# A two-layer decoder trunk on eight cores: the residual stream turned channel-major

## The chip, the cores and the metric

The kernel runs on the 8 cores of one Trainium2 chip. Each core computes one of the 8 sequences of the batch, with the same program and no talk between cores. The metric is the device time of the slowest core, in microseconds.

## The reference

Each sequence has 2048 tokens of 1024 channels (f32). Two layers follow each other, each a mixer and a SwiGLU FFN with a hidden width of 2816, each behind an RMSNorm and added to the residual stream h; a last RMSNorm gives the output.

- Norm: `y = x * rsqrt(mean(x*x) + 1e-6) * w`, over the 1024 channels of a token.
- Layer 0: one projection to seven parts. Three of 512 channels make a short causal convolution of width 3 (`b * conv(c * a)`). Four make a gated linear recurrence (HGRN2) with 4 heads and a state of 128 x 128 per head. Both halves are joined and go through one output projection of 1024 x 1024 (called mix_out below).
- Layer 1: multi-scale retention with 4 heads (keys of 256, values of 512), rotary phases on q and k, a normalization per head, a gate, and an output projection of 2048 x 1024 (ret_out).
- FFN: `h + (silu(hn @ Wg) * (hn @ Wu)) @ Wd` (the projections gate_up and down).

## The kernel before

**Order of work.** `program_steps` (L196) yields one list of steps, and each of the five engines walks through it and issues its own part of each step. So every engine executes strictly in the order of this list, and waits on semaphores for the others. There is no planner: where a step stands in the list is where all its parts stand in each engine's queue.

**Data.** h lies token-major in SBUF, `h[128 tokens, 16 tiles, 1024 channels]` in f32. The projections contract over channels, so they need the normalized stream channel-major: `hnT[128 channels, 8 blocks, 2048 tokens]` in bf16. The weights come as 116 tiles of 512 KB (in bf16) through a ring of 12, issued by GpSimd (POOL) as soon as the step "used" names their forerunner.

**A norm**, per tile of 128 tokens, has three steps (class `Norm`, L173): "ms", the square of 1024 channels on ACT with the sum as accumulator (L771); "scale", mean, epsilon and power -0.5 on POOL (L1142, L1144) and the multiplied tile xn, in bf16, on POOL (L1166; for the first four tiles on DVE, L921); "flip", eight transposes on TensorE by the identity (L563), and the eviction into hnT with the norm's weight on DVE (L913). These steps are spread between the matmuls of the stage ahead, with a lag of one and three tiles.

**Stages.** At the start x arrives in 16 tiles, 4 groups of 512 tokens; conv units of 3 x 8 matmuls follow (a, c, b), 16 in all, and with the last eight of them the first four q and f projections. The recurrence is a loop of 18 steps i: the state work of tile i-1 ("rec"), q and f of one head of a later group ("proj", until i = 11), the gate and V of tile i, the scores of tile i, and the output projection of tile i-2 (two halves of 512 channels, 8 matmuls each). The jobs of q and f pass through ACT (Silu L799, Tanh L803, Ln L810, Exp L816 and L817), a scan on DVE (L951) and a subtraction on POOL (L1175); the scores are masked on DVE (L977, L978) before TensorE uses them (L643). Y goes from token-major to channel-major by a transposing DMA (L1250), as in retention (L1266).

The FFN has four groups of hidden channels; a gate_up unit is 2 x 8 matmuls of 512 tokens, with Silu on ACT (L847) and the product on DVE (L1020); down adds 128 tokens by 512 channels to h (DVE, L882). In the first hidden group the units go by token group (two units each), so that FFN work can start before all tiles are normalized; the two units of group 0 are issued while the mixer ends. Retention is a loop of 67 steps over 4 heads by 16 tiles, with rotary projections into a ring of three q and k buffers ahead of it, and ret_out three tiles behind. The last norm writes 512 KB per tile of 128 tokens to DRAM (L1125, L1274).

All matmul groups pass through one helper, `project` (L558), so its line stands for nearly all of TensorE's work.

## Time and profile before

| | us |
|---|---|
| median of the 2 runs shown | 1855.88 (1831.28 and 1880.47) |
| the profiled execution | 1852.2 |
| its span, core 4 | 1850.6 |
| spans of the eight cores | 1813.4 to 1850.6 |
| busy on core 4: TensorE (PE) | 1775.0 |
| DVE | 916.8 |
| POOL | 630.6 |
| ACT | 484.0 |

The profile shows one execution, on its slowest core. The profiled execution's own time is 1.6 us more than its span. PE is TensorE, PEld its weight loads, DVE VectorE, ACT ScalarE, POOL GpSimd. Busy times of matmuls overlap, so a busy TensorE need not be at its peak. The granted clock is given as a share of 2.4 GHz.

### The profile page before, as it was taken

Reading aid. Unit: us, or ns where it says so; the run is one execution under the profiler, and the core shown is the slowest. Engines: PE = TensorE matmul, PEld = TensorE weight load, DVE = VectorE, ACT = ScalarE, POOL = GpSimd, SP = SyncE. Lnnn points to the kernel's source line nnn. Section 1 sums busy time; section 2 is a strip of 40 time slices with the busy share of each in tenths; the row PEclk is TensorE's granted clock in tenths of the full one; section 3 lists DMA queues with packets and bytes.
Section 4 is the critical chain, followed back from the end, with each engine's and each line's share of the span. In section 5 each row is a group of like instructions: output and inputs, shape, how many; then the busy total and the mean of one; then the engine's idle time right before and its main releaser. Section 6 shows DMA issues by size and latency. Waiting matters only on the chain.

```text
span 1850.6 us, 27249 instructions; the slowest of 8 cores (1813.4 to 1850.6 us)
## 1 busy us (share of the span) xinstructions
PE 1775.0 (96%) x8686; PEld 836.5 (45%) x8860; DVE 916.8 (50%) x1611; ACT 484.0 (26%) x874; POOL 630.6 (34%) x816
## 2 busy tenths in 40 slices
PE   4898999989999999999999999999989999999998
PEld 2343455534444444444444444444444444444443
DVE  4544466626234343266666666666752523324228
ACT  3345677410110101122222222223331011010113
POOL 4302455610000000047677667677871000000002
PEclk9887799999999999999999999999999999999999
DMA  8612003251222222212025125223242212121004
GB/s 238 107 23 37 10 10 58 37 98 24 52 46 41 41 45 36 45 24 46 18 41 89 18 40 89 41 38 63 41 72 46 46 28 41 35 46 23 1 1 182
DMA packets 67273, 93.42 MB, mean 50 GB/s; under 512 B 46400, under 2 KB 46656, under 8 KB 67136
## 3 DMA queue, kind: packets, MB, share of 16 engines
q0 software_dynamic: 16704, 60.82, 19.7%
q1 hardware_dynamic: 50144, 30.76, 6.7%
q8 instruction: 76, 1.25, 0.3%
q14 instruction: 61, 0.50, 0.1%
q10 hardware_dynamic: 288, 0.10, 0.0%
HBM read 133.60 MB, written 8.39 MB: 77 GB/s over the span
## 4 chain that ended last, share of the span: by engine, by line
PE 89%; issue 3%; POOL 3%; DMA 2%; DVE 2%; ACT 1%; POOLq 0%; DVEq 0%; ACTq 0%; SPq 0%
PE pm L558 83%; PE pm L730 1%; PE pm L735 1%; DMA arena<-arena 1%; PE pm L563 1%; DMA h<-x 1%; POOL xn L1166 1%; PE pm L726 1%; DVE h L882 1%; POOL nst L1144 0%; PE pm L628 0%; DMA wring<-wtiles 0%; ACT junk L771 0%; PE pm L717 0%; POOL arena L1235 0%
## 5 line engine op out<-in xcount | busy, mean ns | idle before, releaser
L558 PE MATMUL pm<-hnT,wring 128*128 128x512 bf16 x3883 | 892.5, 387 | 12.3 <-DVE hnT L913 5.2
L558 PEld LDWEIGHTS pm<-hnT,wring 128*128 128x128 bf16 x3968 | 393.5, 100 | 488.8 <-issue 78.4
L558 PE MATMUL pm<-wring,arena 128*128 128x512 bf16 x2126 | 495.6, 382 | 16.6 <-DMA arena<-arena 11.1
L882 DVE TENSOR_TENSOR h<-pm,h 128x512 f32<-128x512 f32 x416 | 286.2, 689 | 226.0 <-PE pm L558 216.6
L1020 DVE TENSOR_TENSOR arena<-pm,arena 128x512 bf16<-128x512 f32 x176 | 121.7, 692 | 455.2 <-PE pm L558 449.8
L558 PEld LDWEIGHTS pm<-wring,arena 128*128 128x128 bf16 x2176 | 212.2, 98 | 269.5 <-issue 23.5
L1135 POOL DMA_DIRECT2D wring<-wtiles x116 | 64.8, 562 | 714.1 <-PE pm L558 676.8
L558 PE MATMUL pm<-wring,hnT 128*128 128x512 bf16 x1249 | 299.1, 383 | 1.7
L847 ACT ACTIVATE arena<-pm 128x512 f32<-128x512 f32 x176 | 104.9, 597 | 736.1 <-PE pm L558 736.1
L558 PEld LDWEIGHTS pm<-wring,hnT 128*128 128x128 bf16 x1280 | 122.9, 99 | 136.2 <-issue 12.3
L771 ACT ACTIVATE junk<-h 128x1024 bf16<-128x1024 f32 x80 | 84.3, 1054 | 115.7 <-DVE h L882 99.5
L859 ACT ACTIVATE arena<-pm 128x512 bf16<-128x512 f32 x64 | 38.2, 597 | 287.4 <-PE pm L558 270.4
L913 DVE TENSOR_TENSOR hnT<-pm,cpk 128x1024 bf16<-128x1024 bf16 x64 | 77.5, 1217 | 22.7 <-PE pm L563 22.5
L1230 POOL TENSOR_TENSOR arena<-arena 128x512 bf16<-128x512 f32 x64 | 81.4, 1271 | 8.7 <-ACT arena L867 4.8
L1235 POOL TENSOR_TENSOR arena<-arena 128x512 f32<-128x512 f32 x64 | 81.2, 1268 | 0.5 <-ACT arena L874 0.5
L1142 POOL TENSOR_SCALAR nst<-nst 128x1 f32<-128x1 f32 x80 | 15.4, 193 | 189.0 <-ACT junk L771 184.7
L1112 DVE SCALAR_TENSOR_TENSOR arena<-arena,pm 128x512 f32<-128x512 f32 x112 | 72.0, 684 | 2.2 <-issue 0.8
L1166 POOL TENSOR_SCALAR xn<-h,nst 128x1024 bf16<-128x1024 f32 x60 | 67.2, 1120 | 14.5 <-POOL nst L1144 14.5
L563 PE MATMUL pm<-ident,xn 128*128 128x128 bf16 x512 | 41.6, 229 | 28.3 <-DVE xn L921 15.2
L1223 POOL TENSOR_SCALAR arena<-arena 128x1024 bf16<-128x1024 f32 x60 | 62.6, 1043 | 16.4 <-DVE arena L1112 14.4
L867 ACT ACTIVATE arena<-pm,arena 128x512 f32<-128x512 f32 x64 | 49.7, 777 | 51.6 <-POOL arena L1220 51.6
L1218 POOL TENSOR_TENSOR arena<-arena,nst 128x1 f32<-128x1 f32 x64 | 35.3, 551 | 70.8 <-DVE arena L1100 70.8
(107 smaller groups left out, 1172.7 us busy)
## 6 DMA issues: line engine op xcount, KB each, us to landing
wring<-wtiles POOLq DMA_DIRECT2D x116, 512.0 KB, 7.3
h<-x SPq DMA_DIRECT2D x16, 512.0 KB, 12.2
out<-arena SPq DMA_DIRECT2D x16, 512.0 KB, 2.6
arena<-arena SPq DMA_TRANSPOSE x80, 2.4
xn<-positions SPq DMA_DIRECT2D x4, 256.0 KB, 6.1
arena<-ret_norm_w SPq DMA_DIRECT2D x4, 256.0 KB, 7.5
arena<-norm_final_w SPq DMA_DIRECT2D x1, 512.0 KB, 9.0
smask<-c_smask SPq DMA_DIRECT2D x1, 256.0 KB, 17.1
```

Of the source, the lines that this page charges most:

```text
L558: mm = eng.matmul(out, lhsT=lhs[i], rhs=rhs[i], start=i == 0, stop=i == n - 1)
L771: sq = eng.activation(out=junk[:], in_=h[:, t, :], func=AF.Square, scale=1.0, accum_out=nst[:, t:t + 1])
L847: si = eng.activation(out=sgt[i2], in_=bk.of("ffg", l, gi, c, g)[:, 0:GS], func=AF.Silu, scale=1.0)
L882: bk.release(eng.tensor_tensor(out=hs, in0=bk.of(*use)[:, :], in1=hs, op=ALU.add), *use)
L913: to = eng.tensor_tensor(out=hnT[:, :, t * 128:(t + 1) * 128], in0=pt, in1=nw[p].unsqueeze(2).to_broadcast([128, KD, 128]), op=ALU.mult)
L1020: up = eng.tensor_tensor(out=aT[:, c, g * GS:(g + 1) * GS], in0=bk.of(*use)[:, 0:GS], in1=sgt[i2], op=ALU.mult)
L1112: up = eng.scalar_tensor_tensor(out=Ur[:, a, :], in0=Ur[:, a, :], scalar=gC, in1=pkv[:, :], op0=ALU.mult, op1=ALU.add)
L1135: w_in[issued % NS].mark(eng.dma_start(out=ring[:, issued % NS, :], in_=dr["wtiles"][issued]), by=16)
L1166: xn_ok.mark(eng.tensor_scalar(out=xn[t % NXN][:], in0=h[:, t, :], scalar1=nst[:, 32 + t:33 + t], scalar2=1.0, op0=ALU.mult, op1=ALU.mult) ...
L1223: stb_ok.mark(eng.tensor_scalar(out=stb[n % 2], in0=Ur[:, :, :], scalar1=gC, scalar2=1.0, op0=ALU.mult, op1=ALU.mult), n)
L1230: ys_ok.mark(eng.tensor_tensor(out=y_sb[n % 2], in0=y1, in1=gsb[n % 2], op=ALU.mult), n)
L1235: gs_ok.mark(eng.tensor_tensor(out=gsb[n % 2], in0=gsb[n % 2], in1=rnw[n // T % 2], op=ALU.mult), n)
```

## The change

The residual stream is kept channel-major, `h[128 channels, 8 blocks, 2048 tokens]`; x is handed over in that layout and the output is written in it. With it change:

- **The norms.** The steps ms, scale and flip go, and with them the tiles xn, the transposes and the evictions. A norm now works on groups of 512 tokens (in the last norm the last 512 are two groups of 256) and eight blocks k of 128 channels. "sq": ACT squares a block into bf16 (in the very first group DVE takes the odd blocks). "sum": POOL adds the eight squares to one bf16 tile (two of four blocks before retention and in the last norm), through a ring of two square buffers. "stat": TensorE multiplies that tile by a 128 x 128 matrix of ones, which gives the sum over all channels in every row. In the first norm and the last group no POOL sum is made, but eight matmuls ("part"). "root": ACT takes Ln and then Exp with a factor of -0.5. "hn": DVE multiplies h, the norm's weight and the root into hnT, one block at a time; POOL takes three of eight blocks in the first norm and two in the last.
- **The output projections** mix_out, ret_out and down take the weights as the stationary and 512 tokens as the moving operand, per block k of 128 channels, so they need all four tiles of a token group: mix_out and ret_out run in later steps, two blocks a step, and the last group's eight blocks come in the last step of the loop.
- **Where the norm's steps stand.** Finished groups are put into a queue `later`, and two or three of its steps are taken at a fixed place of each following step: after "log" in the recurrence, after ret_qk in retention, after each gate_up in the FFN, after each block of down. Ahead of a gate_up that needs a group, what is left of the group is taken at once (`until`).
- The q and k ring is two deep instead of three, rotary runs five instead of six parts ahead; y's transposed tiles are kept per group of 512; the convolution mask is uint8 and the masks of retention are made from the causal mask. The FFN uses seven PSUM banks instead of six. The output leaves in 40 pieces instead of 16.

The core of the diff:

```diff
-    h = sbt("h", [128, T, D], F32)
+    h = sbt("h", [128, KD, SL], F32)
 ...
+    def norm_group(p, g):
+        if p == EV:
+            for k in range(KD):
+                yield ("part", p, g, k)
+        else:
+            yield ("stat", p, g)
+        yield ("root", p, g)
+        for k in range(KD):
+            yield ("hn", p, g, k)
+
+    def until(p, g):
+        while ("hn", p, g, KD - 1) in later:
+            yield later.popleft()
+
+    def gate_up(l, p, gi, li, jp, ci, g):
+        yield from until(p, g)
         yield ("gate_up", l, gi, li * 2 + ci, jp, ci, g, count["gate_up"] % 2)
         count["gate_up"] += 1
+        if later:
+            yield from some(2)
 ...
     for u in range(NU):
+        if u != 1:
+            yield ("conv", u)
+        if u in (0, 1):
+            yield ("taps", u)
+        if u in (1, 2, 4):
+            g = {1: 1, 2: 2, 4: 3}[u]
+            if u > 1:
+                yield ("taps", u)
+            for k in range(KD):
+                yield ("sq", EV, g, k)
+            yield from norm_group(EV, g)
 ...
     for i in range(T + 2):
         j = i + TPG
+        G_, part = (i - 5) // 4, (i - 5) % 4
+        mix = [(G_, 2 * part), (G_, 2 * part + 1)] if i >= 5 else []
 ...
         yield from job("log", j)
+        if i <= T:
+            yield from some(2 if later and later[0][0] == "stat" else 3)
         if i < T:
             yield ("V", i)
         if i == T + 1:
             for ci in range(2):
+                yield from gate_up(0, F0, 0, 0, 0, ci, 0)
+            mix = [(G_, k) for k in range(KD)]
 ...
+        for n, m in enumerate(mix):
+            yield ("mix_out",) + m
+            yield ("sq", F0) + m
+            if n == 0:
+                yield from job("exp", j)
 ...
+        if mix and mix[-1][1] == KD - 1:
+            later.extend(norm_group(F0, G_))
 ...
+    def before_retention(g, k):
+        yield ("sq", RT, g, k)
+        if k == 1:
+            yield from some(2)
+        elif k > 1:
+            yield from some(2 if k > 5 else 1)
 ...
     for n in range(NT + 3):
+        G_, part = (n - 6) // 4, (n - 6) % 4
+        out = [(G_, 2 * part), (G_, 2 * part + 1)] if n >= 6 else []
+        if n == NT + 2:
+            out = [(G_, k) for k in range(KD)]
 ...
     def tensor_program(eng):
+            elif s[0] == "stat":
+                _, p, g = s
+                n = segments(p)[g][1]
+                m = parts(p, g)
+                ps = bk.take(pe, bank7() if stage == "recurrence" else 6, "stat", p, g)
+                pe.wait_ge(sum_ok, sum_ok.at(p, g, KD - 1))
+                project(ps[:, 0:n], [ones[:]] * m, [ssq[i][:, 0:n] for i in range(m)], ("stat", p, g))
 ...
     def scalar_program(eng):
+                    if len(squares) >= NSQ:
+                        act.wait_ge(sum_ok, sum_ok.at(*squares[-NSQ]))
 ...
+                sq_act.mark(eng.activation(out=to, in_=h[:, k, cs], func=AF.Square, scale=1.0), p, g, k)
 ...
+                act_step.mark(eng.activation(out=ps[:, 0:n], in_=ps[:, 0:n], func=AF.Ln, scale=1.0 / D, bias=eps))
 ...
+                up = eng.activation(out=root[:, 0:n], in_=ps[:, 0:n], func=AF.Exp, scale=-0.5)
 ...
     def vector_program(eng):
+            elif s[0] == "hn" and s[3] not in pool_share(s[1], s[2]):
 ...
+                hn_dve.mark(eng.scalar_tensor_tensor(out=to, in0=h[:, k, cs], scalar=weight, in1=root[:, 0:n], op0=ALU.mult, op1=ALU.mult), p, g, k)
 ...
     def pool_program(eng):
+                other = sqr[ring_of[p, g, k - 1]] if first == 1 else psq
+                sum_ok.mark(eng.tensor_tensor(out=(ssq[i] if last else psq)[:, 0:n], in0=other[:, 0:n], in1=sqr[ring_of[p, g, k]][:, 0:n], op=ALU.add), p, g, k)
```

## Rows read from the trace of the kernel before

**Rows 1.** Cores: span, mean granted clock.
```profile
core 0: 1813.4 us, clock 0.992
...
core 4: 1850.6 us, clock 0.976
```

**Rows 2.** Windows (header first): three stretches of core 4, then core 0.
```profile
core 4: us, PE busy (x) PEld busy (x) DVE busy (x) ACT busy (x) POOL busy (x), PEclk, DMA share, GB/s
71.70:231.00 159.30, 150.32 (x621) 66.36 (x631) 71.62 (x135) 80.00 (x145) 37.45 (x44) 0.79 0.19 31
500.00:550.00 50.00, 49.74 (x228) 22.64 (x232) 17.66 (x30) 8.28 (x14) 2.11 (x4) 1.00 0.21 35
1303.00:1366.00 63.00, 61.76 (x356) 31.50 (x361) 46.66 (x88) 23.97 (x40) 55.43 (x71) 1.00 0.17 34
...
71.70:231.00 159.30, 148.83 (x771) 72.23 (x769) 85.32 (x166) 97.16 (x184) 51.87 (x61) 0.97 0.17 32
```

**Rows 3.** Waits of PE: us in total, times, longest us.
```profile
PE pm L563 <- DVE xn L921: 15.2, 4, 13.3
PE pm L563 <- POOL xn L1166: 11.3, 6, 4.6
PE pm L558 <- DMA arena<-arena: 11.1, 2, 6.1
PE pm L643 <- DVE arena L978: 7.6, 2, 4.9
PE pm L558 <- DVE hnT L913: 5.2, 3, 1.8
```

**Rows 4.** Timeline, a flip and its successor: start us, us, what, [idle before].
```profile
364.52 0.61 PE L563 MATMUL pm<-ident,xn 128*128 128x128 bf16 x8
364.97 7.07 PE L558 MATMUL pm<-hnT,wring 128*128 128x512 bf16 x31
```

**Rows 5.** Groups by line: count, busy us, mean ns, idle before and releaser.
```profile
L847 ACT ACTIVATE arena<-pm 128x512 f32<-128x512 f32 x176 | 104.9, 597 | 736.1 <-PE pm L558 736.1
...
L1020 DVE TENSOR_TENSOR arena<-pm,arena 128x512 bf16<-128x512 f32 x176 | 121.7, 692 | 455.2 <-PE pm L558 449.8 <-ACT arena L847 5.5
...
L1235 POOL TENSOR_TENSOR arena<-arena 128x512 f32<-128x512 f32 x64 | 81.2, 1268 | 0.5 <-ACT arena L874 0.5
```

**Rows 6.** Timeline, ACT and DVE in one step of the recurrence.
```profile
241.62 0.81 ACT L810 ACTIVATE arena<-arena,small 128x512 f32<-128x512 f32 x1
...
244.95 0.63 ACT L816 ACTIVATE arena<-arena 128x512 f32<-128x512 f32 x1 [1.01 <-POOL arena L1175]
244.98 0.41 DVE L978 TENSOR_TENSOR arena<-pm,cmask 64x256 bf16<-64x256 f32 x1
245.31 0.67 DVE L882 TENSOR_TENSOR h<-pm,h 128x512 f32<-128x512 f32 x1
...
246.68 0.28 ACT L839 ACTIVATE junk<-pm 128x128 bf16<-128x128 f32 x1 [0.19 <-PE pm L645]
...
248.62 1.28 ACT L799 ACT_TABLE_LOAD   x1
...
253.15 1.28 ACT L810 ACT_TABLE_LOAD   x1
254.44 0.81 ACT L810 ACTIVATE arena<-arena,small 128x512 f32<-128x512 f32 x1
```

**Rows 7.** Timeline, POOL beside DVE; then line L963: ns min/median/max.
```profile
246.54 1.27 POOL L1182 TENSOR_TENSOR arena<-arena 128x512 bf16<-128x512 f32 x1 [1.68 <-ACT arena L817]
...
246.80 1.56 DVE L963 SCALAR_TENSOR_TENSOR arena<-arena 128x512 bf16<-128x512 f32 x1
...
L963 DVE SCALAR_TENSOR_TENSOR arena<-arena x16: 679/788/1558, 114.4 to 323.8; 128x512 bf16<-128x512 f32 x16
```

**Rows 8.** Timeline, 16 matmuls after a wait and 16 without one.
```profile
377.04 5.13 PE L558 MATMUL pm<-wring,arena 128*128 128x512 bf16 x16 [5.00 <-DMA arena<-arena]
...
389.81 3.62 PE L558 MATMUL pm<-hnT,wring 128*128 128x512 bf16 x16
```

**Rows 9.** Timeline, TensorE in the last stage.
```profile
1801.22 41.60 PE L558 MATMUL pm<-wring,arena 128*128 128x512 bf16 x188
```

More of the change, by code:

```diff
@@ L1 @@
+import collections
 import math
@@ L196, in program_steps, with pool_share, vector_share, parts @@
+def pool_share(p, g):
+    if p == EV:
+        return (5, 6, 7)
+    if p == FIN:
+        return (6, 7) if g < 4 else (5, 6, 7)
+    return ()
+def vector_share(p, g):
+    return [k for k in range(KD) if k not in pool_share(p, g)]
+def parts(p, g):
+    if p == EV or (p == FIN and g == 4):
+        return KD
+    return 2 if p in (RT, FIN) else 1
 def program_steps():
-    np0, npf, np1, npg = Norm(EV, 0, 1), Norm(F0), Norm(RT), Norm(F1)
     count = {"gate_up": 0, "rope": 0}
-    def gate_up(l, norm, gi, li, jp, ci, g, begin=False):
-        yield from norm.upto(g * TPG + TPG - 1)
+    later = collections.deque()
+    def norm_group(p, g):
+        if p == EV:
+            for k in range(KD):
[5 more added lines that the diff above has]
+            yield ("hn", p, g, k)
+    def some(n):
+        for _ in range(min(n, len(later))):
+            yield later.popleft()
+    def until(p, g):
+        while ("hn", p, g, KD - 1) in later:
+            yield later.popleft()
+    def gate_up(l, p, gi, li, jp, ci, g):
+        yield from until(p, g)
@@ L203, in gate_up @@
         yield ("gate_up", l, gi, li * 2 + ci, jp, ci, g, count["gate_up"] % 2)
         count["gate_up"] += 1
-        if begin:
-            return
-        if norm.n < T + 3:
-            yield from norm.step()
-        elif l == 0:
+        if later:
+            yield from some(2)
+        elif l == 0 and (gi > 0 or li > 0):
             yield ("rope", count["rope"])
             count["rope"] += 1
-    def norm_step():
-        for s in np0.step():
-            yield s
-            if s[0] == "scale" and s[2] >= 8:
-                yield ("load", 1 if s[2] < T - 1 else 2)
@@ L253, in program_steps @@
             yield ("used", [("qf", j % 4)])
-        npf_steps = list(npf.step()) if i >= 3 else []
-        for s in npf_steps:
-            if s[0] != "ms":
-                yield s
         if 1 <= i <= T:
@@ L325, in program_steps @@
             yield ("ret_qk", n)
+        if 1 <= n <= NT + 1:
+            yield from some(2 if later and later[0][0] == "stat" else 3)
         if n == NT + 1:
             for ci in range(2):
-                yield from gate_up(1, npg, 0, 0, 0, ci, 0, begin=True)
+                yield from gate_up(1, F1, 0, 0, 0, ci, 0)
         if 1 <= n <= NT:
@@ L416, in emit @@
     invf = cpk[:, 52:53]
[L417 to L419 removed]
+    fw = cpk[:, 56:64]
+    ones = sbt("ones", [128, 128], BF16)
+    root = sbt("root", [128, GS], F32)
+    psq = sbt("psq", [128, GS], F32)
+    sqr = [sbt("sqr%d" % i, [128, GS], BF16) for i in range(NSQ)]
+    ssq0 = sbt("ssq0", [128, GS], BF16)
+    nst = sbt("nst", [128, 4], F32)
+    half, eps = nst[:, 0:1], nst[:, 1:2]
     AR = Arena(sbt("arena", [128, ARENA], F32), ARENA)
@@ L559, in project @@
             bk.fill(mm, *use)
-        def flip(out, src, n, use):
-            for k in range(n):
-                tr = eng.transpose(out=out[:, k * 128:(k + 1) * 128], in_=src[:, k * 128:(k + 1) * 128], identity=ident[:])
-            bk.fill(tr, *use)
         def hn_cols(g):
```

622 lines of the change are left out of this document (335 added, 287 removed).

## The prediction, made blind

> **What bounds the kernel now.** I read the cores first: the profiled execution took 1852.2 us, 3.7 us under the median of the runs shown (1855.88); its span is 1850.6 us on core 4, while core 0 needs 1813.4 [rows 1]. The busy times by stretch come next [rows 2]. From 500 to 550 us TensorE loads 232 weights in 50 us, so a matmul of 512 columns costs 50/232 = 0.2155 us and nothing stands between two of them. From 71.7 to 231 us core 4 is granted 0.79 of the clock and starts 621 matmuls, where core 0 gets 0.97 and starts 771 in the same stretch: 150 x 0.2155 = 32 of the 37 us between the two spans arise there. The waits of TensorE [rows 3] add up to some 50 us, 28 of them in the first norm (the two on xn, and 1.6 of the wait on hnT). So the kernel is a row of matmuls with few holes, and a change can win only TensorE's own time or these holes, and lose by making new ones.
>
> **TensorE's own stream.** A transposed tile is 8 matmuls by the identity; the next matmul starts 0.45 us after the first of them [rows 4], 0.056 us each, though the profile's mean duration for one is far longer. 64 tiles go: 16 at the start (7.2 us), 48 later (21.6 us). Added: 32 matmuls with ones at the start (6.9 us), 4 + 8 + 4 for the three inner norms (3.4 us), and 6 of 512 and 10 of 256 columns in the last one (2.4 us). The output projections keep their count of 512-column matmuls; only operands change sides. That is 28.8 against 12.7: 16.1 us less. Whether the span gets it depends on what each stage waits for.
>
> **Start and first norm.** Per 512 tokens there are now eight squares (0.597 us each by the eviction of the same shape, L847 [rows 5]), eight sums, Ln, Exp and eight multiplies, in place of four chains through ACT, POOL, PE and DVE. The first chain gets shorter by 2 to 3 us, but for groups 2 and 3 the sums stand in TensorE's queue ahead of the next conv unit and wait for ACT, which first evicts the unit just finished: 0.6 + 0.7 + 8 x 0.6 = 6 us each, and 7 us for group 1, which waits for x. 19 us of holes replace the present 28.1 less 13.3 for the first wait, some 15 [rows 3]. I take 0, between -10 (the three holes close) and +8 (each has a slow restart too).
>
> **Recurrence, work moved.** mix_out now needs four tiles of y. So steps 2 to 4 of the loop have none, and the last step has all eight of group 3: 3 x 16 x 0.2155 = 10.3 us of matmuls move to where nothing else is left. Do the three steps get shorter for it? Rows 6 follow one step, from one Ln to the next 12.82 us later, with TensorE full. Without flips TensorE needs 12.4. Without mix_out a loop remains: Ln ends 242.43, the scan and the masks end 245.39 (2.96), then scores times V and the state (0.9), q and f (3.45), the gate (1.72), then Silu, table load and Ln (2.7): 11.9 us with the handovers. The two steps without mix_out now show it: TensorE waits 4.9 and 2.7 us for L978 [rows 3]. So 3 x 0.5 comes back: +8.8, between 0 and +10.3.
>
> **Recurrence, order on ACT.** The square of the first mix_out column block stands ahead of Exp in ACT's queue, and waits for the addition to h, which on DVE comes behind the scan and the masks. By rows 6: Ln's end to the addition's end 3.55, square 0.6, Exp twice and G 1.55, square 0.6, four head squares 1.9, load, Silu and Tanh 2.4, Silu, load and Ln 2.7, together 13.3 us against 12.83. Seven steps (5 to 11): +3.3. In two of them three multiplies by the root stand on DVE ahead of the masks. No such multiply (h and root, both in SBUF) is in the trace; L963 has the same form and takes 0.679 to 1.558, median 0.788 [rows 7]. I take the median: 2 x 3 x 0.79 = +4.8. Together +8.1, between -3 (TensorE still decides, 0.43 less a step) and +13 (1.558 each). Steps 12 to 17 lose their flips but gain multiplies between y and the masks: -1 (-3 to +3).
>
> By the page "ScalarE: Activation LUTs" of the Trainium skill (What ACT_TABLE_LOAD costs) a switch of tables costs about 2.66 us with its drain, and the two in each such step would make that term an estimated 19 us more. The trace disagrees: the load at 253.15 lasts 1.28 and Ln starts at 254.44, with no gap [rows 6].
>
> **Starts of the two FFNs.** Here the order of steps costs most surely. The multiplies of a group are issued behind the gate-up that precedes their use, and DVE runs in order: it takes up the product of that unit (0.692 [rows 5]) only when TensorE is through with it, then the multiplies, and TensorE has nothing but the unit that needs them. FFN 0: four multiplies before group 2 (0.8 + 4 x 0.79 = 4.0), eight before group 3 (7.1). FFN 1: two and eight (2.4 + 7.1). A wait of 5 us now costs 5.13 - 3.62 = 1.5 us more in the 16 matmuls behind it [rows 8], so 1.5 for each 7.1. One wait of 1.8 us on hnT goes at each place (of the 5.2 in rows 3), and 1.8 us of flips. So 11.1 + 1.5 - 3.6 = +9.0 and 9.5 + 1.5 - 3.6 = +7.4; at 0.679 a multiply together +14, at 1.558 +33. The waits for the transposing DMA (5.0 and 6.1 [rows 3]) stay: what stands in front of them is as long as before.
>
> **Norm before retention, retention, last stage.** The flips of 16 tiles (7.2) give way to 8 sums (1.7). The sums of a group wait at block 1 of the next group, 2.6 us after TensorE left the last block, for addition, square and POOL add: 0.7 + 0.6 + 1.27 with DVE behind by one multiply, 3.7. So 1.1 three times: -2.2 (-5.5 to +8). In the last head POOL is busy 55.4 of 63 us [rows 2]; 1.9 us of its work a step go and 1.75 adds of 1.268 [rows 5] come, so it holds the step near 7 us and of 5.4 us of flips only some 1 is won: -1 (-4.6 to +9). The last stage (41.6 us of TensorE [rows 9]) gains 2.4 us of sums and four such waits: +6.8 (0 to +16). Two q/k buffers instead of three: the roll of POOL into the older one comes a step after its last reader, 0; the outputs leave in 40 pieces beside matmuls, 0.
>
> **Sum**: 0 + 8.8 + 8.1 - 1 + 9.0 + 7.4 - 2.2 - 1 + 6.8 = +35.9: 1852.2 + 35.9 = **1888 us**, 1.7% over the median. About 2% (37 us) is what a measurement here tells from no change.
>
> **Rivals.**
> *The port decides.* A DVE multiply of two SBUF operands that meets a POOL operation waits it out: at 246.80 L963 takes 1.56 while POOL's product of 1.27 runs [rows 7]. Where POOL's adds and DVE's multiplies together exceed TensorE's time for a group, they decide. Before retention 6 x 1.268 + 8 x 0.69 = 13.1 against 10.8 (+4 in all); last stage 8 x 1.268 + 6 x 0.69 = 14.3 against 10.8 (+12 with the short group); last head 6.5 + 2.1 = 8.6 a step against 7.0, six times (+10); recurrence +7. That is 33 us more: 1921, slower. Against it: TensorE may run up to seven banks ahead of DVE there. The Trainium skill states this as a lock ("SBUF — State Buffer", Who interferes with whom): with two SBUF inputs the later of the two engines fully blocks; by that rule this rival is the forecast. The row agrees for one shape; L963's median stays at 0.788.
> *TensorE decides alone.* All holes stay covered and the 16.1 us come back: 1836. For it: the few holes in rows 3. Against it: in two steps without mix_out DVE's masks already make TensorE wait.
> *The clock* (the side on which it is not slower). If the slowest core keeps the clock that core 0 has from 72 to 231 us, 37 us go: 1851. It decides if the new holes before 160 us keep core 4 at it. Against it: core 4 fell with its first long run without a wait, and that run stays. The 37 us are the whole distance between the two spans [rows 1].
>
> **How the numbers follow.** Forecast 0.40 (its own range 1870 to 1906), port 0.27, TensorE alone 0.15, clock 0.13, the last two together 0.05 (1800 to 1820). The range takes 1842 to 1924. Slower by over 2% (above 1893): a third of the forecast and nearly all of the port, 0.38. Faster by over 2% (below 1819): 0.07. Within: 0.55.
>
> **What would show it.** Waits of TensorE for the multiplies (DVE, into hnT) near 7 us once at the start of each FFN; three more waits on the masks early in the recurrence; a period near 13.3 us in steps 5 to 9; multiplies of 1.3 to 1.6 us before retention and in the last stage if the port decides, 0.7 to 0.8 if not. Wrong would be: no such wait at the FFNs' starts, or steps 2 to 4 near 9 us.

## The result: slower by 6%, where 2% was forecast

The changed kernel takes 1942.5 to 1965.5 us, the kernel before 1831 to 1854; the ratio is 1.0593, 95% interval 1.0457 to 1.073. The forecast was 1888 us (ratio 1.017), its range ended at 1924. In some executions, the profiled one among them, the cores of one die or of both run at a lower clock and take longer: such executions are left out of these times, and in the profiled one I read core 4, on the other die than cores 0 and 1. For the kernel before I read core 0, which had no stretch at 0.79 like that of core 4 in [rows 2]. The cores of the changed kernel first (span, mean granted clock):

```profile
core 1: 1969.9 us, clock 0.944
...
core 4: 1933.8 us, clock 0.971
```

Between these two cores, core 0 before and core 4 after, lie 1933.8 - 1813.4 = 120.4 us; between the slowest cores it is some 110 (by the ratio), as before these paid for that stretch. Where they arise is read from three lines of code in each kernel: the masks of the recurrence, the products of the FFN and the state matmuls of retention. First the kernel before on core 0, then after on core 4 (duration min/median/max, first and last start):

```profile
L978 DVE TENSOR_TENSOR arena<-pm,cmask x16: 404/406/408, 155.0 to 331.9; 64x256 bf16<-64x256 f32 x16
L1020 DVE TENSOR_TENSOR arena<-pm,arena x176: 680/692/693, 343.4 to 1764.3; 128x512 bf16<-128x512 f32 x176
L726 PE MATMUL pm<-arena x64: 376/379/379, 828.6 to 1335.1; 128*128 128x512 bf16 x64
```

```profile
L1098 DVE TENSOR_TENSOR arena<-pm,cmask x16: 404/406/406, 161.0 to 359.8; 64x256 bf16<-64x256 f32 x16
L1140 DVE TENSOR_TENSOR arena<-pm,arena x176: 690/692/693, 374.7 to 1857.0; 128x512 bf16<-128x512 f32 x176
L821 PE MATMUL pm<-arena x64: 376/379/379, 888.6 to 1400.0; 128*128 128x512 bf16 x64
```

With the single products of these lines (ends of the first, 8th, 88th, 89th, 96th and last) the span falls into stages. What is left out, two stretches in the middle of the FFNs, takes 386.8 us each in both kernels.

| stage (us) | before | after | more | forecast |
|---|---|---|---|---|
| start to the first masks | 155.0 | 161.0 | 6.0 | 0 |
| recurrence, first to last masks | 177.3 | 199.2 | 21.9 | 5.6 |
| to the first product | 11.8 | 15.2 | 3.4 | - |
| first eight units of FFN 0 (group 3's mix_out among them) | 32.9 | 57.9 | 25.0 | 19.3 |
| before retention | 64.8 | 68.5 | 3.7 | -2.2 |
| retention | 506.5 | 511.4 | 4.9 | -1 |
| to FFN 1's first product | 11.2 | 13.6 | 2.4 | - |
| first eight units of FFN 1 | 31.9 | 57.4 | 25.5 | 7.4 |
| last stage | 48.4 | 76.1 | 27.7 | 6.8 |
| sum | | | 120.5 | 35.9 |

(Forecast of the recurrence: its order 8.1 and -1, less 1.5 for the steps without mix_out; the 10.3 us of moved matmuls stand with the units.) TensorE's waits on core 4, in answer to [rows 3]: us in total, times, longest.

```profile
PE pm L733 <- DVE arena L1098: 32.5, 14, 5.1
PE pm L622 <- DVE hnT L1041: 21.5, 4, 7.7
PE pm L622 <- POOL arena L1279: 19.7, 7, 4.1
PE pm L622 <- DVE h L1004: 19.2, 4, 7.5
PE pm L641 <- ACT arena L878: 18.8, 9, 6.4
PE pm L668 <- DVE hnT L1041: 11.4, 7, 3.7
```

There are four kinds of new waits: for masks, for multiplies (L1041 into hnT), for POOL's sums (L1279), and for banks that DVE's additions to h (L1004) have not emptied. Those of the first norm (most of L641 and L668) come to 29 us, to 28 before. All TensorE's waits add up to 145 us, to 48 on core 0 before. A second loss goes with them: a mean clock of 0.971 over 1933.8 us is (1 - 0.971) x 2 x 1933.8 = 112 us at 1.2 GHz; before, on core 0, it was 29. The main terms were then tested by edits; the retention loop and the matmuls that move to the ends of the mixers have no edit of their own.

### The profile page after: what moved, and what is told of

Same layout as the page of the kernel before. It is cut to its first block, busy times and chain, and to the rows that moved or that the text cites. A ratio compares the mean times of both kernels' runs of the same rounds, so it can differ in the third digit from the quotient of the medians.

```text
span 1969.9 us, 26621 instructions; the slowest of 8 cores (1933.8 to 1969.9 us)
## 1 busy us (share of the span) xinstructions
PE 1827.6 (93%) x8460; PEld 828.7 (42%) x8460; DVE 955.9 (49%) x1685; ACT 537.7 (27%) x952; POOL 674.7 (34%) x737
## 4 chain that ended last, share of the span: by engine, by line
PE 80%; DVE 7%; issue 4%; ACT 4%; POOL 3%; DMA 1%; DVEq 0%; ACTq 0%; POOLq 0%; SPq 0%
PE pm L622 75%; DVE hnT L1041 3%; POOL psq L1279 1%; PE pm L825 1%; PE pm L830 1%; DVE h L1004 1%; ACT sqr L878 1%; PE pm L668 1%; DMA h<-x 1%; PE pm L821 1%; ACT arena L878 1%; ACT L887 0%; DMA arena<-arena 0%; ACT pm L887 0%; DVE arena L1071 0%
## 5 line engine op out<-in xcount | busy, mean ns | idle before, releaser
L622 PEld LDWEIGHTS pm<-hnT,wring 128*128 128x128 bf16 x3848 | 386.0, 101 | 524.6 <-issue 138.9
L622 PE MATMUL pm<-arena,wring 128*128 128x512 bf16 (+1 forms) x2224 | 519.1, 388 | 4.4 <-DMA arena<-arena 2.0
L1004 DVE TENSOR_TENSOR h<-pm,h 128x512 f32<-128x512 f32 (+1 forms) x424 | 286.1, 678 | 240.0 <-PE pm L622 239.8
L622 PEld LDWEIGHTS pm<-arena,wring 128*128 128x128 bf16 x2224 | 223.0, 101 | 272.7 <-issue 58.8
L622 PE MATMUL pm<-wring,hnT 128*128 128x512 bf16 x1280 | 308.2, 387 | 3.3 <-DVE h L1004 2.7
L1041 DVE SCALAR_TENSOR_TENSOR hnT<-h,cpk,root 128x512 bf16<-128x512 f32 x116 | 116.5, 1052 | 19.0 <-ACT root L892 19.0
L878 ACT ACTIVATE sqr<-h 128x512 bf16<-128x512 f32 (+1 forms) x128 | 77.5, 614 | 156.8 <-DVE h L1004 136.3
L1279 POOL TENSOR_TENSOR psq<-sqr 128x512 f32<-128x512 bf16 (+1 forms) x24 | 27.2, 1135 | 188.0 <-ACT sqr L878 188.0
L1279 POOL TENSOR_TENSOR psq<-psq,sqr 128x512 f32<-128x512 f32 (+1 forms) x56 | 67.3, 1201 | 65.7 <-ACT sqr L878 64.4
L1361 POOL TENSOR_TENSOR arena<-arena 128x512 bf16<-128x512 f32 x64 | 82.3, 1286 | 13.4 <-ACT arena L989 9.6
L989 ACT ACTIVATE arena<-pm,arena 128x512 f32<-128x512 f32 x64 | 49.8, 778 | 48.1 <-POOL arena L1351 48.1
L1349 POOL TENSOR_TENSOR arena<-arena,nst 128x1 f32<-128x1 f32 x64 | 37.3, 582 | 63.6 <-DVE arena L1218 63.6
L1340 POOL TENSOR_TENSOR arena<-arena 128x512 bf16<-128x512 f32 x32 | 40.7, 1271 | 20.8 <-DVE arena L1194 20.8
```

The lines of the kernel that those rows point to most:

```text
L622: mm = eng.matmul(out, lhsT=lhs[i], rhs=rhs[i], start=i == 0, stop=i == n - 1)
L878: sq_act.mark(eng.activation(out=to, in_=h[:, k, cs], func=AF.Square, scale=1.0), p, g, k)
L1004: bk.release(eng.tensor_tensor(out=h[:, k, cs], in0=bk.of(*use)[:, 0:n], in1=h[:, k, cs], op=ALU.add), *use)
L1041: hn_dve.mark(eng.scalar_tensor_tensor(out=to, in0=h[:, k, cs], scalar=weight, in1=root[:, 0:n], op0=ALU.mult, op1=ALU.mult), p, g, k)
L1279: sum_ok.mark(eng.tensor_tensor(out=(ssq[i] if last else psq)[:, 0:n], in0=other[:, 0:n], in1=sqr[ring_of[p, g, k]][:, 0:n], op=ALU.add), ...
L1361: ys_ok.mark(eng.tensor_tensor(out=y_sb[n % 2], in0=y1, in1=gsb[n % 2], op=ALU.mult), n)
```

## Experiments

Unless a row says otherwise, an experiment is an edit of the changed kernel, read on its fastest core or one within 2.1 us of it. Its stages (us; the table above has what each is, and the two short stretches to the first products are left out):

| kernel | start | recurrence | units FFN 0 | before ret. | retention | units FFN 1 | last | span |
|---|---|---|---|---|---|---|---|---|
| before | 155.0 | 177.3 | 32.9 | 64.8 | 506.5 | 31.9 | 48.4 | 1813.4 |
| after | 161.0 | 199.2 | 57.9 | 68.5 | 511.4 | 57.4 | 76.1 | 1933.8 |
| multiplies earlier | 161.6 | 199.3 | **44.2** | 68.5 | 511.3 | **44.4** | 73.2 | 1904.9 |
| squares later | 161.5 | **195.4** | 58.4 | 68.6 | 511.4 | 57.4 | 76.5 | 1930.8 |
| sums later | 162.1 | 199.3 | 57.9 | **65.1** | 512.2 | 56.2 | **74.4** | 1929.5 |
| filler | 161.8 | **192.0** | 58.3 | 68.5 | 511.3 | 56.9 | 74.4 | 1925.6 |
| turns (with multiplies earlier) | 160.4 | 199.1 | **40.7** | 69.3 | 511.3 | **44.8** | 73.2 | 1897.1 |
| first norm, DVE alone | **177.0** | 199.6 | 57.9 | 70.4 | 511.6 | 58.1 | 73.6 | 1950.9 |
| last stage (with sums later) | 161.3 | 199.1 | 57.9 | 65.1 | 512.2 | 55.9 | **66.4** | 1920.3 |
| recurrence | 160.3 | **178.0** | 57.6 | 68.8 | 511.4 | 57.2 | 74.1 | 1909.6 |
| all | 160.7 | 178.2 | 40.2 | 65.1 | 508.0 | 48.9 | 66.8 | 1862.0 |
| all, sums on TensorE | 160.9 | 178.0 | 40.4 | 65.1 | 508.0 | 49.1 | **63.6** | 1859.4 |
| all, first norm | **154.3** | 177.4 | 40.1 | 66.6 | 507.8 | 49.2 | 66.9 | 1857.5 |
| the last one | 156.6 | 177.8 | 40.3 | 65.1 | 507.7 | **41.5** | 63.4 | 1847.6 |

On the cores read, stages that an edit leaves alone repeat within some 2 us, the last one within 3. Other cores of the same executions can be longer in the recurrence by 2.4 us and in the units of an FFN by 4.

**Multiplies earlier.** The order of steps at an FFN's start, on the timeline of the kernel after (start us, us, what, [idle before]):

```profile
403.74 0.69 DVE L1140 TENSOR_TENSOR arena<-pm,arena 128x512 bf16<-128x512 f32 x1 [1.44 <-PE pm L622]
404.35 2.73 DVE L1041 SCALAR_TENSOR_TENSOR hnT<-h,cpk,root 128x512 bf16<-128x512 f32 x4
407.33 5.02 PE L622 MATMUL pm<-hnT,wring 128*128 128x512 bf16 x15 [3.77 <-DVE hnT L1041]
...
412.40 3.62 PE L622 MATMUL pm<-hnT,wring 128*128 128x512 bf16 x16
...
417.36 0.69 DVE L1140 TENSOR_TENSOR arena<-pm,arena 128x512 bf16<-128x512 f32 x1 [4.14 <-ACT arena L969]
417.97 5.38 DVE L1041 SCALAR_TENSOR_TENSOR hnT<-h,cpk,root 128x512 bf16<-128x512 f32 x8
423.61 1.87 PE L622 MATMUL pm<-hnT,wring 128*128 128x512 bf16 x4 [7.58 <-DVE hnT L1041]
```

This is the wait as forecast: the product, four multiplies, TensorE 3.77 us late; the product, eight multiplies, 7.58 us late. The 15 matmuls after the first wait take 5.02 us, 16 of the next unit 3.62.

```diff
-        yield from until(p, g)
+        yield from until(p, min(g + 1, NG - 1))
```

> Edit: ahead of each gate-up of the first hidden unit the norm's steps are taken up to the next token group, not only to its own, so DVE gets the multiplies of a group one or two products earlier. Theory (DVE's order at the FFNs' starts): TensorE's four waits for the multiplies (3.8 and 7.6 us in FFN 0, 2.4 and 7.7 us in FFN 1) go, with the slow matmuls behind each; the first eight units take some 44 us each instead of 57.9 and 57.4, the whole loses about 25 us (21 to 32). Rival (DVE has simply more work than it can do there): TensorE waits as long for banks that DVE has not emptied; under 8 us are won.

Measured: both stages lose 13.7 and 13.0 us, the span 29. Of waits of 11.3 us in FFN 0 and 10.1 in FFN 1, 0.7 is left in each; the rest of the gain, 3.0 and 3.6 us, fits the slow matmuls behind them. The theory holds, the rival falls.

**Filler.** In steps 1 to 4 of the recurrence nothing of mix_out is there, and TensorE waits in each for the masks (kernel after):

```profile
188.70 0.26 PE L733 MATMUL pm<-arena 128*128 128x128 bf16 x1 [3.22 <-DVE arena L1098]
202.37 0.27 PE L733 MATMUL pm<-arena 128*128 128x128 bf16 x1 [3.22 <-DVE arena L1098]
216.04 0.27 PE L733 MATMUL pm<-arena 128*128 128x128 bf16 x1 [3.22 <-DVE arena L1098]
```

A step takes 13.67 us there.

```diff
                 po = bk.take(pe, 7, "o", t)
+                if t < 12:
+                    pe.wait_ge(*bk.freed("conv", "b", NU - 1))
+                    for _ in range(18 if t == 0 else 13 if t < 5 else 4):
+                        eng.matmul(po[:, :], lhsT=ones[:], rhs=mixc[:, 0, 0:GS], start=True, stop=True)
```

> Edit: before its wait for the masks in steps 1 to 12 of the recurrence TensorE runs matmuls of 512 columns whose result is overwritten (18 once, 13 in four steps, 4 in seven). They do work that the kernel does not need. Theory (each wait costs the clock as well): with TensorE busy in the waits the stretches at half clock between 161 and 330 us go, steps 2 to 4 take 12.2 to 12.8 us instead of 13.7 though the loop is otherwise the same, and the recurrence gets 5 to 9 us shorter. Rival (the falls of the clock are not from these waits, or fall where TensorE waits anyway): the period of steps 2 to 4 stays at 13.5 us or more and nothing is won, or the filler makes it longer.

Measured: the masks in the kernel with filler,

```profile
198.19 0.41 DVE L1102 TENSOR_TENSOR arena<-pm,cmask 64x256 bf16<-64x256 f32 x1
210.41 0.41 DVE L1102 TENSOR_TENSOR arena<-pm,cmask 64x256 bf16<-64x256 f32 x1
222.62 0.41 DVE L1102 TENSOR_TENSOR arena<-pm,cmask 64x256 bf16<-64x256 f32 x1
```

come every 12.21 us. The windows tell why: the same 69 us of after and of this kernel (busy time of PE, PEld, DVE, ACT, POOL with counts, granted clock, DMA share, GB/s).

```profile
161.00:230.00 69.00, 54.74 (x289) 29.36 (x296) 28.31 (x78) 40.67 (x90) 29.49 (x30) 0.88 0.05 10
```

```profile
161.00:230.00 69.00, 66.72 (x386) 33.51 (x385) 31.13 (x86) 45.22 (x104) 33.43 (x35) 1.00 0.05 10
```

The window shows 97 more matmuls; 70 of those that the edit puts there (18 and 4 x 13) are useless. The stretch is at full clock instead of 0.88. With no step shortened, the loop gains 1.46 us a step: in the kernel after, TensorE's part of it (scores times V, q, f, gate) began at 1.2 GHz after each wait (the granted clock is 0.50 from 189 to 191 us, 1.00 from 192 to 199, 0.50 again from 202.4 to 205). The whole recurrence gains 7.2 us. In steps 6 to 9 (13.94 us in both) four fillers change nothing, so another chain decides there. "TensorE: Matmul & The Clock Gate" in the Trainium skill (HAM oscillation) describes such a loop, in which TensorE's waits send it back to the lower clock in every pass; the trace agrees, at 3.2 us of wait and 13.7 us a pass.

**Squares later.** The chain of steps 5 to 9 in the kernel after, ACT and POOL:

```profile
273.02 0.72 ACT L938 ACTIVATE arena<-arena,small 128x512 f32<-128x512 f32 x1
...
273.75 0.61 ACT L878 ACTIVATE sqr<-h 128x512 bf16<-128x512 f32 x1
...
274.56 1.16 POOL L1279 TENSOR_TENSOR ssq<-psq,sqr 128x512 bf16<-128x512 f32 x1 [0.80 <-ACT sqr L878]
...
275.68 1.26 POOL L1313 TENSOR_TENSOR arena<-arena 128x512 bf16<-128x512 f32 x1
...
277.02 1.28 ACT L920 ACT_TABLE_LOAD   x1 [1.63 <-POOL arena L1313]
```

Exp (L938) is ready for the product of q (L1313) at 273.7, but POOL first waits for a square and adds it; the next Silu's table load waits for that product. The product starts 2 us late.

```diff
+        for q in due:                      # after "rec" of the next step
+            yield ("sq", F0) + q
...
             yield ("mix_out",) + m
-            yield ("sq", F0) + m
+            if i <= T:
+                due.append(m)
+            else:
+                yield ("sq", F0) + m
```

> Edit: in the recurrence the two squares of a step (and POOL's sums of them) stand behind the head squares of the next step, not behind the output projection's own additions. Theory (order on ACT and POOL): a square no longer stands ahead of Exp, and POOL's sum of 1.16 us no longer ahead of the product of q that the next Silu waits for; steps 5 to 9 take about 12.8 us as in the kernel before, not 13.9, and the recurrence (first to last masks, 199 us on an undisturbed core) gets 6 to 10 us shorter. Rival (the slower clock after each wait sets the step): the period stays above 13.5 us and under 3 us are won.

Measured: steps 6 to 9 take 12.38 us, better than the 12.8 of before, as the theory says; but the recurrence of this core loses only 3.8 us. Part of the shortfall is not the edit's: cores enter the recurrence in two ways, with a first step of 13.2 us and four of 13.7, like core 4 of the kernel after (199.2 us in all), or with 14.7 and 13.9, like its cores 2, 3, 5 and 6 (201.4 to 201.6). The core read here is of the second kind: against its like it loses 6.1 us, the cores of the first kind lose 4.3 (194.9). Some of the gain goes to the sums, which are now asked for in the step in which they are made: TensorE waits 1.24 and 4.44 us for them. Both edits in one kernel, the sums a step later again and the filler in five steps:

```diff
+        over = due[-1][0] if due and due[-1][1] == KD - 1 else None   # a group's last square
...
+        if over is not None:               # at the end of that step
+            later.extend(norm_group(F0, over))
...
+                if t < 5:
+                    pe.wait_ge(*bk.freed("conv", "b", NU - 1))
+                    for _ in range(18 if t == 0 else 13):
+                        eng.matmul(po[:, :], lhsT=ones[:], rhs=mixc[:, 0, 0:GS], start=True, stop=True)
```

> Edit: the squares of a step behind the next step's head squares and the norm's sum one step later than that, and filler matmuls (no work of the kernel) in the waits of the first five steps. Theory (order on ACT and POOL in steps 5 to 11, clock in steps 1 to 4): both gains add up, first to last masks 182 to 187 us instead of 199. Rival (what the squares give in the middle is lost to late sums at the end, as 4.4 us were before): 190 us or more.

Measured: 178.0 us, better than the range and level with before. The steps read 12.2 from step 2 to step 5 and 12.38 from there to step 10. So the two edits together give back 21.2 of the 21.9 us of the recurrence. Filler alone, the clock in the steps without mix_out, gives 7.2; the rest is the order of the norm's work on ACT, POOL and DVE, and no run separates the squares from the sums and multiplies that move with them.

**Turns.** The two waits for banks, the first at the end of the recurrence, the second between the last blocks of ret_out (kernel after):

```profile
365.93 1.13 DVE L1127 SCALAR_TENSOR_TENSOR arena<-pm,arena 128x128 bf16<-128x128 f32 x4 [4.54 <-POOL arena L1328]
366.97 1.41 DVE L1041 SCALAR_TENSOR_TENSOR hnT<-h,cpk,root 128x512 bf16<-128x512 f32 x2
...
368.30 1.28 DVE L1004 TENSOR_TENSOR h<-pm,h 128x512 f32<-128x512 f32 x2
...
369.23 5.29 PE L622 MATMUL pm<-hnT,wring 128*128 128x512 bf16 x16 [4.62 <-DVE h L1004]
...
1427.42 2.32 DVE L1041 SCALAR_TENSOR_TENSOR hnT<-h,cpk,root 128x512 bf16<-128x512 f32 x2 [3.10 <-ACT root L892]
...
1429.66 0.68 DVE L1004 TENSOR_TENSOR h<-pm,h 128x512 f32<-128x512 f32 x1
1430.27 1.70 DVE L1041 SCALAR_TENSOR_TENSOR hnT<-h,cpk,root 128x512 bf16<-128x512 f32 x2
...
1432.71 9.47 PE L622 MATMUL pm<-hnT,wring 128*128 128x512 bf16 x31 [7.46 <-DVE h L1004]
```

DVE stands at y or at a multiply whose root is not there, and behind it are the additions that free TensorE's banks.

```diff
+        if i == T:                         # before "y"
+            for m in mix:
+                yield ("mix_out",) + m
+                yield ("sq", F0) + m
...
-            if n == NT + 2 and i in (3, 5, 6):
+            if n == NT + 2 and i == 3 and later and later[0][0] == "stat":
```

> Edit, on top of the earlier multiplies: at the two turns from a mixer to its FFN the additions of the output projection stand ahead of y (first layer) or of the norm's multiplies (second layer) on DVE, no multiplies are taken between the last group's eight blocks, and the sum of the norm there takes a bank that the next gate-up does not want. Theory (DVE keeps banks that TensorE waits for: 4.6 and 2.9 us in FFN 0, 4.3 and 7.5 us in FFN 1): these waits go too; the first eight units take 35 to 39 us in both FFNs instead of 44.2 and 44.4, the stretches of 15.2 and 13.6 us ahead of them lose 2 to 4 us, the whole is about 20 us faster than with the earlier multiplies alone. Rival (the multiplies that are put off are late then): TensorE waits for multiplies of group 2 instead, the units stay above 42 us.

Measured: 7.8 us of the 20. At the first turn 5.5 us go ahead of the first product and 3.5 in the units, and the waits of 4.6 and 2.9 us are gone. At the second turn nothing is won: the units stay at 44.8, as the rival said, but with other waits than it named, and the stretch ahead of them is 1.3 us longer. TensorE waits 4.77 us for a bank that Identity (L996 there) empties late, since the variance work that it needs stands on POOL behind four weight loads and two sums, and 3.50 us for a sum. The kernel with all edits takes these up.

**Sums later; last stage.** In the last norm of the kernel after:

```profile
1880.65 2.29 DVE L1041 SCALAR_TENSOR_TENSOR h<-h,cpk,root 128x512 f32<-128x512 f32 x2
1880.74 1.66 POOL L1279 TENSOR_TENSOR psq<-sqr 128x512 f32<-128x512 bf16 x1 [2.42 <-ACT sqr L878]
1882.49 0.63 ACT L878 ACTIVATE sqr<-h 128x512 bf16<-128x512 f32 x1 [1.95 <-POOL psq L1279]
...
1885.96 0.59 PE L622 MATMUL pm<-ssq,ones 128*128 128x512 bf16 x1 [3.60 <-POOL arena L1279]
```

ACT's square waits for POOL (ring of two), POOL's sum takes 1.66 instead of 1.16 beside DVE's multiplies, these 2.29 for two instead of 1.49; TensorE waits 3.6 us at the end of it.

```diff
+    def spread(k):                         # one multiply a block, sums at block 3
+        if later and (k > 3 or later[0][0] == "hn"):
+            yield from some(1)
+        if k == 3:
+            yield from some(2)
...
-        if k == 1:
-            yield from some(2)
-        elif k > 1:
-            yield from some(2 if k > 5 else 1)
+        yield from spread(k)
...
-        if g == 4 and k >= 2:
-            yield ("part", FIN, g, k - 2)
...
+        if g == 4 and k >= 5:
+            yield ("part", FIN, g, k - 5)
```

> Edit: before retention and in the last norm TensorE's sum of a group stands behind block 3 of the next group instead of block 1, and the multiplies follow one a block, the last four of them in the group after that. Theory (the sum is asked for too early): TensorE's waits for POOL's sums (1.6, 4.1, 1.2 us before retention; 1.6, 3.6, 3.7, 4.0 us at the end) shrink below 1 us each; the last stage takes 60 to 66 us instead of 76, the stretch before retention 65 to 66 instead of 68.5; the whole loses 12 to 20 us. Rival (DVE and POOL hold each other up and together need more than TensorE): the waits move to banks that DVE has not emptied; the last stage stays above 71 us.

Measured: the stretch before retention as the theory (65.1), the last stage as the rival (74.4). There the new order made a wait of its own (this kernel's timeline):

```profile
1889.23 1.26 POOL L1303 TENSOR_TENSOR h<-h,root 128x512 f32<-128x512 f32 x1
1890.59 0.60 ACT L896 ACTIVATE root<-pm 128x512 f32<-128x512 f32 x1 [3.94 <-POOL h L1303]
...
1898.56 0.58 PE L626 MATMUL pm<-ssq,ones 128*128 128x512 bf16 x1 [7.25 <-POOL arena L1283]
```

Exp may not overwrite the root before POOL, which is behind, has read it for block 7. With POOL's blocks first, on top of the sums later:

```diff
-        return (6, 7) if g < 4 else (5, 6, 7)
+        return (0, 1) if g < 4 else (0, 1, 2)
```

> Edit: the sums at block 3 and one multiply a block, as before, and in the last norm POOL's multiplies are the first two blocks of a group instead of the last two. Theory (Exp waits until POOL, which is behind with the sums, has read the one root buffer: 3.9 and 3.2 us; and the scaling of blocks 6 and 7 stands in the chain to the sum on ACT): with POOL's share first, the last stage falls from 74.4 to 62 to 68 us. Rival (DVE and POOL block each other, and their work alone is too much): it stays above 71 us, with waits of TensorE for sums above 3 us.

Measured: 66.4 us, within the theory's range, with waits for sums of 2.1 to 2.9 us left.

**First norm.** POOL's multiplies given to DVE:

```diff
-        return (5, 6, 7)                   # first norm: POOL's blocks
+        return ()
```

> Edit, on the changed kernel: in the first norm DVE makes all eight multiplies of a group, POOL none. Theory (the port): DVE's multiplies of two SBUF operands wait out POOL's (five take 7.1 to 8.5 us beside three of POOL, at 1.2 to 1.75 each), so eight alone at 0.745 take 6.0 us; the start up to the first masks gets 2 to 6 us shorter than 161.8. Rival (POOL's share is work taken off DVE): three more multiplies a group cost DVE 2.2 us each of four times, the start gets 2 to 8 us longer.

Measured: 15 us longer on the core read (177.0 to 182.9 us on the eight cores, 160.3 to 162.1 in the kernel after), and neither reason is why. DVE's multiplies up to 120 us, in the kernel after on core 7 and in this one (count, busy us, mean ns):

```profile
L1041 DVE SCALAR_TENSOR_TENSOR hnT<-h,cpk,root 128x512 bf16<-128x512 f32 x20 | 29.8, 1553 | 16.0 <-ACT root L892 16.0
```

```profile
L1041 DVE SCALAR_TENSOR_TENSOR hnT<-h,cpk,root 128x512 bf16<-128x512 f32 x32 | 21.6, 746 | 37.5 <-ACT root L892 37.5
```

Thirty-two alone need 21.6 us, twenty beside POOL's twelve 29.8. But POOL, with nothing to multiply, now issues nine weight loads at once, while x is still coming. POOL's timeline in this kernel:

```profile
16.92 4.79 POOL L1246 DMA_DIRECT2D wring<-wtiles  x9
```

The loads of x (KB each, median us from issue to landing), here and then in the kernel after:

```profile
h<-x SPq DMA_DIRECT2D x16, 512.0 KB, 20.9
```

```profile
h<-x SPq DMA_DIRECT2D x16, 512.0 KB, 11.5
```

ACT waits 30.7 us for x here, 9.0 in the kernel after. So the edit changed two things. Repeated with the loads held back until the group's last multiply, on top of all other edits (the kernel "all" below):

```diff
+                pool.wait_ge(hn_dve, hn_dve.at(EV, s[2], KD - 1))   # ahead of a load
```

> Edit, on top of all: DVE makes all eight multiplies in the first norm, and the weight loads wait for the last multiply of their group, so that they are issued when POOL's multiplies would have let them, not earlier beside the loads of x. Theory (the port makes POOL's share worthless there, and the 15 us lost without that wait came from the weight loads beside x): the first masks come 2 to 5 us earlier than in the kernel with all edits. Rival (POOL's share is a real relief): 2 to 8 us later.

Measured: the first masks at 154.2 to 158.3 us on the eight cores, against 160.3 to 163.1 with POOL's share. The means differ by 5.5 us: the way of the theory, a little over its 2 to 5. The loads have no part in it, as x lands in 11.8 us here and in 12.1 in the kernel "all" (medians). The Trainium skill states this as an exclusive lock of the port pair that DVE and GpSimd share, into which a DVE instruction with two SBUF inputs runs when GpSimd reads SBUF ("SBUF — State Buffer", Who interferes with whom); the two means, 746 and 1553 ns, agree.

**All together.** Multiplies earlier, recurrence, turns, last stage; at the second turn also the sums a step later, the loads behind the step and the banks in another order:

```diff
+        if n == NT:                        # the last head's loads, a step later
+            yield ("used", spent)
...
+                if n < NT - 1:             # the others, at once
+                    yield ("used", spent)
...
-            return (0, 1, 2, 3, 4, 5, 7)[(rot["pm"] - 1) % 7]
+            return (0, 1, 2, 3, 4, 7, 5)[(rot["pm"] - 1) % 7]
```

> Edit: all that won so far in one kernel (earlier multiplies at the FFNs' starts; additions ahead of y at the first turn and the free bank; squares and sums one step later in the recurrence; filler matmuls in its first five steps; sums at block 3, one multiply a block, POOL's share first), and for the second turn three things: the squares of the last head's output projection, and so POOL's sums of them, behind the next step's variance work on POOL, which Identity and two banks wait for (4.8 us of TensorE's wait); the multiplies of group 1 split so that they stand behind additions; the first gate-ups of FFN 1 in banks that retention has left. Theory (the gains are of separate waits and add up): an undisturbed core takes 1845 to 1860 us instead of 1934; the first eight units of FFN 1 40 us or less, the stretch of retention 507 to 509 instead of 511.3. Rival (each wait that goes is followed by the next engine's limit): 1875 us or more.

Measured: 1862.0 us (to 1870.3 on the other cores), 2 us above the range. The gains add up everywhere but at the turns: ahead of the first product stand 12.0 us, not the 9.7 of turns alone, and the units of FFN 1 take 48.9. There two waits are left: 4.39 us (up to 8.6 on the other cores) for the transposing DMA, which lands late beside the four weight loads, and 4.52 for the last group's sum, as eight multiplies and POOL's sums lengthen each other (8.99 us for eight, 5.38 in the row at 417.97). Sums on TensorE instead, for the last norm; with it the squares go into two sets of eight buffers, POOL takes three of eight multiplies in every group, and the steps of the norm are placed anew:

```diff
-    if p == EV or (p == FIN and g == 4):
+    if p in (EV, FIN):
         return KD
```

> Edit, on top of all: in the last norm the squares go into two sets of eight buffers and TensorE sums them (eight matmuls with ones a group in place of two), POOL adds nothing and makes three of eight multiplies. Theory (POOL's sums hold up ACT's squares through the ring of two, and DVE's multiplies through the port): the last stage falls from 66 to 53 to 60 us though TensorE gets 1.3 us more a group. Rival (DVE's additions and multiplies alone set the pace): 64 us or more.

Measured: 63.6 us, better by 3.2 and short of the theory (53 to 60). TensorE's waits for POOL are gone (6 us in all are left, at the end), but it makes some 7 us of sums, and 9 us run behind its last matmul.

The last kernel takes that, the first norm's edit, and two of the second turn: the last head's loads wait for the last block of ret_out, and two pieces of the norm no longer follow the first unit of group 1:

```diff
-        if n == NT:
-            yield ("used", spent)
+    yield ("used", spent)                  # behind the last block
...
-            yield from some(2)
+            if (l, g, ci) != (1, 1, 0):
+                yield from some(2)
```

> Edit: all edits together with the sums of the last norm on TensorE and the first norm's multiplies on DVE, the sum of the last group in FFN 1 asked for one gate-up later, and the weight loads that the last head's V and gate set free issued only behind the last output projection (they stand beside the transposing DMA that TensorE waits 4.4 us for). Theory (the remaining waits of that turn are these two): first eight units of FFN 1 40 to 44 us instead of 48.9, an undisturbed core 1843 to 1853 us; against the kernel before (1813 on such a core) it is still 1.5 to 2.5% slower, as the blocks of the last group at both turns (15 us) and the last stage (15 us) stay. Rival (the waits are TensorE's share of a bound that DVE and POOL set): 1857 us or more.

Measured: units of FFN 1 41.5 us, and no core waits for the DMA at that turn; spans in the profiled execution 1845.5 to 1851.4 us; 1853.9 against 1832.0 us, ratio 1.0123 (1.0101 to 1.0145). The core compared has 0.990 of the clock again:

```profile
core 0: 1847.6 us, clock 0.990
```

No version beats the kernel before. Of 120 us 86 came back (1933.8 - 1847.6); the 34 that stay are 15 in the last stage, 17 in the first units of the two FFNs and some 2 elsewhere. The blocks of the last group that moved there, mix_out's 10.3 and ret_out's 5.2 us by their count, would make most of the 17; no run takes them back.

## Why the prediction was wrong

The stages sum to 120.5 us where 35.9 were forecast. Of the 84.6 us between them, 23.8 lie in the first units of the FFNs, 20.9 in the last stage, 16.3 in the recurrence, and some 6 each in the start, the stretch before retention, retention, and the two stretches to the first products. No single step explains it: most terms were too small, as each priced one wait and left out what stood behind it.

**Starts of the FFNs.** The mechanism was right and its waits nearly to the size: 3.77 and 7.58 us (4.0 and 7.1 forecast) in FFN 0, 2.44 and 7.67 (2.4 and 7.1) in FFN 1. Two things beside it were missed. The last eight blocks of ret_out move in the same way as mix_out's, 24 matmuls of 0.2155 = 5.2 us by count, and no term had them. And the step looked for who waits on DVE's multiplies, not for who waits on the additions behind them: banks, 4.6 us (with 2.9 for one that the norm's sum had taken) and 4.3 + 7.5 us.

**Recurrence, work moved.** The step that failed: "Without mix_out a loop remains", at "11.9 us with the handovers". The time stood in the trace before, where two steps have no mix_out. The masks of core 0:

```profile
155.04 0.41 DVE L978 TENSOR_TENSOR arena<-pm,cmask 64x256 bf16<-64x256 f32 x1
168.65 0.41 DVE L978 TENSOR_TENSOR arena<-pm,cmask 64x256 bf16<-64x256 f32 x1
182.52 0.41 DVE L978 TENSOR_TENSOR arena<-pm,cmask 64x256 bf16<-64x256 f32 x1
```

These steps take 13.61 and 13.87 us. I took their waits [rows 3] as a sign of the loop, not their length as its price. The loop is 12.2 us as long as TensorE keeps its clock, 13.7 when it does not. The price of a restart was there too, 1.5 us for a wait of 5 us [rows 8]; I charged it to the two waits of 7 us only.

**Recurrence, order on ACT.** Forecast 13.3 us a step, measured 13.94. ACT's chain came as worked out up to the second square (Ln's end to the first square 3.7 us, 3.55 forecast); the 1.63 us that ACT then waits for the product of q, behind POOL's sum, were not seen, though the prediction names POOL's queue for other stages. Steps 10 and 11, with three multiplies ahead of the masks, take 16.28 each, 2.34 more than their neighbours, 4.7 for both where 4.8 was forecast. From step 12 on the forecast was -1, and 42.7 us were measured against 35.3; with later squares and filler these steps take 39.5, and the rest was not taken apart.

**Start.** 0 forecast, +6.0 measured. TensorE's waits came out as worked out, 29 us after and 28 before, but POOL's share, taken over from the change without a price, cost 5 to 6 us: this is the rival on the port, in a stage for which it was not reckoned.

**Before retention, last head, last stage.** -2.2, -1 and +6.8 forecast, +3.7, +4.9 and +27.7 measured. The form of the wait was right (a sum asked for at block 1), the size was not: 1.1 us forecast, 1.6, 4.1 and 1.2 measured before retention, 1.6, 3.6, 3.7 and 4.0 in the last stage. Three delays add up that were priced singly: DVE late by two multiplies at the end of a group, POOL's add at 1.66 instead of 1.16 to 1.27, ACT's square held by the ring of two. The last stage left even its own bounds (0 to 16): TensorE waits 15.3 us there, where it waited for nothing before, and the granted clock falls from 0.94 to 0.81, for which the bounds held nothing. In retention TensorE's waits rise from 0.8 to 11.8 us, 8.3 of them in the last head: for POOL's sums, and for ACT's L989 (and L996 behind it), which waits for POOL's variance steps, before which sums stand. The forecast had POOL's amount of work there, not its order.

**Rivals.** *The port*: multiplies take 0.94 to 0.97 us on average in the recurrence, before retention, in the last head and in the last stage, 0.74 where POOL is idle and up to 1.75 beside it, so it is real in all four of its places; what it costs there by itself was not isolated. *TensorE alone* fell. *The clock*: from 72 to 231 us core 4 is granted 0.92 after against 0.79 before [rows 2], as that rival said, and still the new waits were worth more than it could give.

**What was to be seen.** The waits near 7 us at each FFN's start and more waits on the masks early in the recurrence (14 in all, 32.5 us) came; the period was 13.9, not 13.3; multiplies were of both lengths.

## What to carry to other kernels

Where each engine runs a written order, ask of each instruction that is put in what stands behind it on that engine, also the evictions that free banks and the DMA issues; at the FFNs' starts the wait that was foreseen was half of the loss. Price a wait of TensorE with the slow matmuls behind it, for short waits too, if the rows show the clock falling there. Work given to POOL to relieve DVE can cost DVE more than it takes, and an edit that frees POOL can move its loads.

## What was not expected of the hardware

- Matmuls of no use, put into TensorE's waits of 3.2 us, made a loop of all engines 1.46 us shorter (13.67 to 12.21), the granted clock of the stretch going from 0.88 to 1.00.
- Twenty multiplies of 128x512 with two SBUF operands beside twelve of POOL took DVE 29.8 us, thirty-two alone 21.6.
- Nine weight loads of 512 KB issued beside the loads of x raised the median landing of these from 11.5 to 20.9 us; a transposing DMA beside four such loads made TensorE wait 4.39 to 8.56 us on the eight cores, and none of them waited for it at that place in the last kernel, where the loads were issued later.
